# Moving every second weight-split subtraction from VectorE to GpSimd in a three-block fp32 forward pass

## The chip, the cores and the metric

The kernel runs on one core of a Trainium2 chip. The metric is device time in microseconds of one execution; the median of several runs is compared. The core has five engines that run their own instruction queues in order and meet through semaphores: TensorE (PE, matmuls; its weight loads are shown apart as PEld), VectorE (DVE), ScalarE (ACT), GpSimd (POOL) and SyncE (SP, which here only starts DMAs). SBUF is the on-chip memory of 128 partitions, PSUM the memory that TensorE writes.

## What is computed

One sequence of 256 tokens, width 1024, float32, goes through two residual blocks and a final layer. The first block has an even layer (gated linear attention with a data-dependent decay, and retention) and an odd layer (mLSTM with a causal convolution), each followed by a squared-ReLU MLP; the second is one attention and convolution layer with modulation. Cut to the main lines:

```
h = rmsnorm(x, g[0]); y = even_mixer(h, ...) or odd_mixer(h, ...)
x = x + rmsnorm(y, g[1])
x = x + rmsnorm(square(relu(rmsnorm(x, g[2]) @ w1)) @ w2, g[3])      # twice, for both layers
mod = silu(c) @ w_ada + b_ada                                       # shift, scale, gate
h = rmsnorm(x) * (1 + scale) + shift
proj = h @ w_in                                                     # 10 parts of 1024 columns
merged = sigmoid(m_attn) * ((attn * silu(g_attn)) @ w_o_attn) + sigmoid(m_conv) * (conv_part @ w_o_conv)
out = rmsnorm(x + gate * (merged @ w_out))
```

All matrix products must have nearly float32 precision.

## The kernel before

**Weight units.** All weights are streamed once from HBM in 170 units of 1 MB (128 partitions x 2048 floats), in a fixed order (`UNITS`). A unit of kind A is 256 columns of an input projection, B is 256 rows of an output projection, C (12 of them, role `ada`) is a piece of the modulation weights, which VectorE multiplies itself. Roles in order: `hf hq hi rq rk rv rgate hgate` and `out0` (even mixer), `up0`/`out1` (its MLP, with six `ada`), `mv mqk mog out2` (odd mixer), `up1`/`out3` (its MLP, with six `ada`), `aq ak av ag`, then four rounds of `cc cx cb cg`, `out4 mc ma out5 out6`.

**High and low half.** A float32 operand is taken as the sum of a rounded high half and a remainder, and a product as three matmuls: high by high, high by low, low by high. For every unit of kind A or B (158 of them, numbered by `SPLIT_OF`) ScalarE copies `raw` to the rounded `wh` (`high`, L1423), and then a subtraction writes `wl = raw - wh` (`split`, L919, recorded under the helper line L911). Activations are split in the same way into `hh`/`hl` and `yh`/`yl`; for the mixers GpSimd makes `yl` (`y_low`, L1702), for the MLPs VectorE does (`hidden_low`, L1145).

**Ring and waits.** `raw`, `wh` and `wl` have 4 slots each (`RING`). Every engine walks the same loop over u; at iteration u the split of unit u + 3 is issued (`splits_at`, L203), two at once in the iteration after the end of a phase (`ENDS`: last units of out0, out1, out2, out3, out5), where none is issued. ScalarE's `high(s)` waits for the DMA and for TensorE to have used unit s - 4; the subtraction waits for `high(s)`; SyncE refills the slot of `raw` when the subtraction is done (`wait_low`, L491); TensorE waits for both halves before unit s. Only VectorE makes the subtraction; semaphore `lo_dve` counts it.

**Other work.** VectorE evacuates part of the PSUM banks, makes the decay differences, queries and picks of the scan of `hi` to `rgate` (18 items of work, one or two per unit; GpSimd multiplies the keys, L1715), rope, the convolution taps (`conv_taps`, L1020), the gating of `hgate` and `mog`, and the norms. In `prenorm(4)` (L949) it writes `hl` of the second block in two steps each, from PSUM to SBUF and then the subtraction of `hh`. ScalarE does functions, squares and copies. GpSimd has only the 16 key products, 18 `y_low` and four memsets.

Of the kernel before, what the change touches and what calls it, by code (L numbers as in the profile page):

```python
# [17 lines left out]
F32 = mybir.dt.float32  # L18
F32R = mybir.dt.float32r
U8 = mybir.dt.uint8  # L20
ALU = mybir.AluOpType
# [21 lines left out]
RING = 4  # L43
# [124 lines left out]
SPLIT_OF = {}  # L168
# [5 lines left out]

LOW_OF = {}
for _u in range(NU):
    _by = "dve" if _u in SPLIT_OF else "ada"
    LOW_OF[_u] = (_by, 1 + sum(_b == _by for _b, _ in LOW_OF.values()))
EVAC = {"hf": "act", "hq": "act", "hi": "act", "rq": "dve", "rk": "dve", "rv": "act", "hgate": "act",
        "rgate": "act", "up0": "dve", "up1": "dve", "mqk": "dve", "mv": "act", "mog": "dve",  # L180
# [9 lines left out]
def at(role, i=0):  # L190

    return next(u for u, it in enumerate(UNITS) if it[3] == role and it[4] == i)


def last_of(role):
    return max(u for u, it in enumerate(UNITS) if it[3] == role)
# [6 lines left out]
def splits_at(u):  # L203
    if u in ENDS:
        return []
    return [s for s in ([u + AHEAD - 1] if u - 1 in ENDS else []) + [u + AHEAD] if 0 <= s < NU]


def build(nc, a, out):
    ctx = ExitStack()  # L210
    with ctx:
# [3 lines left out]
        def place(name, shape, dt, at_byte=None):  # L215
            size = int(np.prod(shape[1:])) * (1 if dt == U8 else 4)
            if at_byte is None:
                at_byte = cursor[0]
                cursor[0] += (size + 31) // 32 * 32
            return nc.alloc_sbuf_tensor_at(name, list(shape), dt, offset=at_byte)  # L220

        raw = place("raw", (P, RING, UELEMS), F32)
        wh = place("wh", (P, RING, UELEMS), F32R)
        wl = place("wl", (P, RING, UELEMS), F32R)
# [45 lines left out]
        gate_dram = nc.dram_tensor("gate_scratch", (1, D), F32, kind="Internal").ap()  # L270

        names = (
            "raw0 raw1 raw2 raw3 hi lo_dve used evac_act evac_dve "
            "d_x0 d_x1 d_small d_tables d_causal d_wg d_u d_bias d_out d_grow d_gate "
            "const d_masks masks cols colsT step_dve lo_ada mod x_ssq x_sd x_rs x_bc x_w x_n x_t hh hl hpart wk "
            "ysq yb ysd yh yl_pool yl_dve yl6 acc mturn "
# [6 lines left out]
        S = {n: ctx.enter_context(nc.semaphore("s_" + n)) for n in names}  # L283
        raw_sem = [S["raw0"], S["raw1"], S["raw2"], S["raw3"]]
# [69 lines left out]
        def items_of(u):  # L354
            return [j for j in range(len(items)) if ITEM_UNITS[j] == u]

        def decays_to(i):

            return sum(lv != 7 for _, lv in items[:i + 1])
# [25 lines left out]
        def y_pairs_before(p, mlp_too):  # L385
            return sum(PHASE_KT[q] // 2 for q in range(p) if mlp_too or q not in (1, 3))

        def y_source(p, i):

            if p == 0:  # L390
                return view(9216 + 512 * i, 512) if i < 4 else view(512 * (i - 4), 512)
            base = {2: 4096, 4: 8192, 5: 6144, 6: 0}[p]
            return view(base + 512 * i, 512)
# [8 lines left out]
        def flat2(t, i):  # L402

            return t[:, 2 * i:2 * i + 2, :].rearrange("p k t -> p (k t)")
# [8 lines left out]
        def wait_used(eng, u):  # L413
            eng.wait_ge(S["used"], u + 1)

        def split_by(u):
            return LOW_OF[u][0]
# [5 lines left out]
        def unit_src(u):  # L423
            kind, w, c0, _, _ = UNITS[u]
            src = a[w]
            if kind != "B":
                return src[:, c0:c0 + UCOLS].rearrange("(k p) c -> p k c", p=P)
            return src[c0:c0 + 2 * P, :].rearrange("(k p) c -> p k c", p=P)
# [73 lines left out]
        def _(eng):  # L502
# [303 lines left out]

            for u in range(NU):
                kind, _, _, role, i = UNITS[u]
                if role in ("up0", "mv", "up1", "aq") and i == 0:
                    x_turn(1 + ("up0", "mv", "up1", "aq").index(role))  # L810
# [888 lines left out]

        @block.gpsimd  # L1700
        def _(eng):
            def y_low(p, i):  # L1702
                eng.wait_ge(S["yh"], y_pairs_before(p, True) + i + 1)
                eng.tensor_tensor(flat2(yl, i), y_source(p, i), flat2(yh, i).bitcast(F32), ALU.subtract).then_inc(S["yl_pool"], 1)

            for u in range(-AHEAD, NU):
                role, i = UNITS[u][3:] if u >= 0 else ("", 0)
                for j in items_of(u):
                    if items[j][1] != 7:

                        half = items[j][0]
                        eng.wait_ge(S["e"], decays_to(j))
                        if j >= 2:
                            eng.wait_ge(S["smm"], j - 1)
                        eng.tensor_tensor(scr2[:, j % 2, :].rearrange("p (h t) -> p h t", h=2),  # L1715
                                          g_qk[:, 2 * half:2 * half + 2, 1, :],
                                          scr1[:, j % 2, :].rearrange("p (h t) -> p h t", h=2), ALU.mult).then_inc(S["k"], 1)
                if u < 0:
                    continue
                if u == at("hgate"):  # L1720
                    y_low(0, 0)
                    y_low(0, 1)
                if u == at("hgate", 1):
                    for j in range(2, 6):
                        y_low(0, j)
                if u == last_of("mog"):
                    for j in range(4):
                        y_low(2, j)
                if role == "cg":
                    y_low(4, i)  # L1730
                if role == "mc":
                    y_low(5, i)
# [33 lines left out]
```

## Time and profile before

| | |
|---|---|
| median of 3 runs | 1052.8 us (1046.65 to 1053.54) |
| the profiled execution | 1052.8 us, span 1050.8 us |
| granted TensorE clock, mean | 0.978 |
| TensorE busy | 1002.0 us, 95% of the span |
| VectorE busy | 675.5 us, 64% |
| ScalarE busy | 511.1 us, 49% |
| GpSimd busy | 50.5 us, 5%, 38 instructions |
| DMA | 187.48 MB, mean 178 GB/s |

The span is the time from the first to the last instruction on the core; the execution's time has a few microseconds around it. Shares are of the span. A share of busy time says little by itself here; what counts is what TensorE waits for in its gaps.

### The profile page before, as it was taken

The numbers are of one execution on the slowest core, as the hardware profiler recorded it, in microseconds if no ns is written. First come the engines' busy times: TensorE is split into PE (matmuls) and PEld (weight loads), VectorE is DVE, ScalarE is ACT, GpSimd is POOL, SyncE is SP. The second block draws the span as 40 slices with busy tenths as digits, with TensorE's granted clock in tenths as the row PEclk, the third lists the DMA queues.
The fourth block names the chain that finished last, engine by engine and source line by source line (L and its number), as shares of the span: only waits on it lengthen the run. The fifth ranks groups of instructions, "written<-read, shape, count | busy, mean of one in ns | idle before, by whom it ended". The sixth has DMA issues, their size and how long they took to land.

```text
span 1050.8 us, 16217 instructions
## 1 busy us (share of the span) xinstructions
PE 1002.0 (95%) x6914; PEld 939.2 (89%) x6914; DVE 675.5 (64%) x809; ACT 511.1 (49%) x567; POOL 50.5 (5%) x38
## 2 busy tenths in 40 slices
PE   4998999999999999989999999998999999999986
PEld 3998999799999988989789999997999999989975
DVE  5679869768666666484667766657534677645453
ACT  6543575554444446454555444456344555445432
POOL 0022312100000000000200000000000000001000
PEclk8999999999999998998999999998999999999999
DMA  9743332737767673432446876693755444456511
GB/s 319 233 153 121 121 120 81 255 126 253 249 214 235 239 229 118 137 120 91 139 152 219 274 233 216 223 236 103 241 185 176 162 160 161 161 200 206 195 41 41
DMA packets 141291, 187.48 MB, mean 178 GB/s; under 512 B 5315, under 2 KB 125604, under 8 KB 141220
## 3 DMA queue, kind: packets, MB, share of 16 engines
q1 hardware_dynamic: 141204, 186.44, 54.5%
q8 instruction: 55, 0.90, 0.4%
q14 instruction: 16, 0.13, 0.0%
q10 hardware_dynamic: 16, 0.01, 0.0%
HBM read 185.37 MB, written 1.06 MB: 177 GB/s over the span
## 4 chain that ended last, share of the span: by engine, by line
PE 50%; DVE 3%; ACT 1%; issue 1%; DVEq 0%; ACTq 0%
PE bank L504 49%; DVE wl L911 1%; ACT wh L1428 1%; DVE arena L917 0%; DVE arena L911 0%; DVE arena L914 0%; PE bank L643 0%; PE bank L796 0%; DVE hl L911 0%; DVE x L917 0%; ACT arena L1421 0%; ACT L1421 0%; DVE yl L911 0%; ACT yh L1494 0%; ACT hh L1421 0%
## 5 line engine op out<-in xcount | busy, mean ns | idle before, releaser
L911 DVE TENSOR_TENSOR wl<-raw,wh 128x2048 fp32r<-128x2048 f32 x158 | 360.5, 2289 | 231.6 <-ACT wh L1428 162.1
L504 PE MATMUL bank<-hh,wh 128*128 128x256 f32 x1312 | 375.2, 290 | 5.3 <-DVE wl L911 5.3
L504 PE MATMUL bank<-hh,wl 128*128 128x256 f32 x1312 | 369.2, 286 | 0.0
L504 PE MATMUL bank<-hl,wh 128*128 128x256 f32 x1312 | 362.6, 284 | 0.7 <-DVE hl L911 0.7
L1428 ACT CAST wh<-raw 128x2048 fp32r<-128x2048 f32 x158 | 298.4, 1906 | 119.0 <-PE bank L504 116.2
L504 PEld LDWEIGHTS bank<-hh,wh 128*128 128x128 f32 x1312 | 253.2, 195 | 6.0 <-issue 5.7
L504 PEld LDWEIGHTS bank<-hh,wl 128*128 128x128 f32 x1312 | 252.9, 195 | 0.0
L504 PEld LDWEIGHTS bank<-hl,wh 128*128 128x128 f32 x1312 | 248.5, 193 | 1.3 <-DVE hl L911 1.1
L504 PE MATMUL bank<-wh,yh 128*128 128x512 f32 x432 | 168.9, 391 | 8.0 <-DVE yl L911 3.1
L504 PE MATMUL bank<-wl,yh 128*128 128x512 f32 x432 | 168.3, 390 | 0.0
L504 PE MATMUL bank<-wh,yl 128*128 128x512 f32 x432 | 168.1, 389 | 0.0
L504 PEld LDWEIGHTS bank<-wh,yh 128*128 128x128 f32 x432 | 81.2, 188 | 26.3 <-ACT wh L1428 4.1
L504 PE MATMUL bank<-wh,hh 128*128 128x256 f32 x352 | 100.9, 291 | 0.0
L504 PE MATMUL bank<-wl,hh 128*128 128x256 f32 x352 | 99.9, 288 | 0.0
L504 PE MATMUL bank<-wh,hl 128*128 128x256 f32 x352 | 98.1, 286 | 0.0
L504 PEld LDWEIGHTS bank<-wh,yl 128*128 128x128 f32 x432 | 81.1, 188 | 17.0
L504 PEld LDWEIGHTS bank<-wl,yh 128*128 128x128 f32 x432 | 81.2, 188 | 16.0
L1421 ACT ACTIVATE work<-work 128x512 f32<-128x512 f32 x32 | 20.2, 632 | 115.2 <-DVE work L917 115.2
L1421 ACT ACTIVATE arena<-bank 128x512 f32<-128x512 f32 x52 | 31.3, 602 | 88.5 <-PE bank L504 88.5
L504 PEld LDWEIGHTS bank<-wh,hh 128*128 128x128 f32 x352 | 69.0, 198 | 0.0
L504 PEld LDWEIGHTS bank<-wl,hh 128*128 128x128 f32 x352 | 68.8, 198 | 0.0
L504 PEld LDWEIGHTS bank<-wh,hl 128*128 128x128 f32 x352 | 67.4, 195 | 0.0
(161 smaller groups left out, 765.0 us busy)
## 6 DMA issues: line engine op xcount, KB each, us to landing
raw<-in_mlp_w SPq DMA_DIRECT2D x64, 1024.0 KB, 5.6
raw<-in_w_in SPq DMA_DIRECT2D x40, 1024.0 KB, 5.1
raw<-in_ev_w_in SPq DMA_DIRECT2D x20, 1024.0 KB, 5.5
raw<-in_w_ada SPq DMA_DIRECT2D x12, 1024.0 KB, 5.1
raw<-in_od_w_in SPq DMA_DIRECT2D x12, 1024.0 KB, 5.4
raw<-in_ev_w_out SPq DMA_DIRECT2D x6, 1024.0 KB, 5.0
raw<-in_od_w_out SPq DMA_DIRECT2D x4, 1024.0 KB, 5.0
raw<-in_w_o_conv SPq DMA_DIRECT2D x4, 1024.0 KB, 4.9
```

The costliest lines, as they stand in the source:

```text
L504: return eng.matmul(o, l, r, start=start, stop=stop, skip_group_check=True)
L911: return eng.tensor_tensor(o, x, y, op)
L1421: return eng.activation(o, x, f, **more)
L1428: eng.copy(wh[:, u % RING, :], raw[:, u % RING, :]).then_inc(S["hi"], 1)
```

## The change

`LOW_OF` says which engine makes the low half of a unit, and its number in that engine's count. Units with an even number in `SPLIT_OF`, but unit 0, are given to GpSimd: 78 of 158. GpSimd gets a function `split` with the same waits and the same subtraction, and issues it in iteration u after the key products and ahead of `y_low`. VectorE leaves those units out. TensorE and SyncE wait for the count of the engine that `LOW_OF` names.

```diff
 for _u in range(NU):
-    _by = "dve" if _u in SPLIT_OF else "ada"
+    _by = "ada" if _u not in SPLIT_OF else "dve" if SPLIT_OF[_u] % 2 == 1 or _u == 0 else "pool"
     LOW_OF[_u] = (_by, 1 + sum(_b == _by for _b, _ in LOW_OF.values()))
...
-            "raw0 raw1 raw2 raw3 hi lo_dve used evac_act evac_dve "
+            "raw0 raw1 raw2 raw3 hi lo_dve lo_pool used evac_act evac_dve "
...
         @block.gpsimd
         def _(eng):
+            def split(u):
+                eng.wait_ge(raw_sem[u % RING], 16 * (u // RING + 1))
+                eng.wait_ge(S["hi"], SPLIT_OF[u] + 1)
+                if u >= RING:
+                    wait_used(eng, u - RING)
+                eng.tensor_tensor(wl[:, u % RING, :], raw[:, u % RING, :], wh[:, u % RING, :].bitcast(F32),
+                                  ALU.subtract).then_inc(S["lo_pool"], 1)
+
...
+                for s in splits_at(u):
+                    if split_by(s) == "pool":
+                        split(s)
                 if u < 0:
                     continue
                 if u == at("hgate"):
```

Since units and `SPLIT_OF` numbers run alike, GpSimd's splits fall on every second iteration: in the scan on hi1, rq1, rk1, rv1, rv3, rgate1; among the mqk units on mqk1 and mqk3; on mog3; on hgate1; and on the first of the two splits that follow the end of a phase.

## Rows read from the trace of the kernel before

**Rows 1.** The page's first part: busy time, share of the span, instructions.
```profile
PE 1002.0 (95%) x6914; PEld 939.2 (89%) x6914; DVE 675.5 (64%) x809; ACT 511.1 (49%) x567; POOL 50.5 (5%) x38
```

**Rows 2.** Timeline, ScalarE, `aq` units (start us, us, engine line op out<-in [idle before])
```profile
739.75 0.59 ACT L1619 COPY arena<-bank 128x512 f32<-128x512 f32 x1 [3.35 <-PE bank L504]
...
745.51 0.59 ACT L1619 COPY arena<-bank 128x512 f32<-128x512 f32 x1 [3.37 <-PE bank L504]
```

**Rows 3.** Groups of the page's part 5: busy, mean ns | idle before.
```profile
L911 DVE TENSOR_TENSOR wl<-raw,wh 128x2048 fp32r<-128x2048 f32 x158 | 360.5, 2289 | 231.6 <-ACT wh L1428 162.1
```

**Rows 4.** Timeline, VectorE and GpSimd together, in the scan and before out2.
```profile
53.80 0.69 DVE L911 TENSOR_TENSOR scr<-arena,scr 128x512 f32<-128x512 f32 x1 [2.80 <-ACT scr L1421]
...
53.84 1.80 POOL L1715 TENSOR_TENSOR scr<-arena,scr 128x512 f32<-128x512 f32 x1 [53.40 <-ACT scr L1421]
...
502.78 0.88 DVE L917 SCALAR_TENSOR_TENSOR arena<-arena,col 128x256 f32<-128x256 f32 x2
...
507.19 2.39 DVE L917 SCALAR_TENSOR_TENSOR arena<-arena,col 128x256 f32<-128x256 f32 x2
...
508.00 1.30 POOL L1704 TENSOR_TENSOR yl<-arena,yh 128x512 fp32r<-128x512 f32 x1 [0.21 <-ACT yh L1489]
```

**Rows 5.** Timeline, VectorE's picks from PSUM over a key product of GpSimd.
```profile
131.93 1.57 DVE L1110 COPY_PREDICATED work<-masks,bank 128x512 f32<-128x512 uint8 x2
...
132.75 1.28 POOL L1715 TENSOR_TENSOR scr<-arena,scr 128x512 f32<-128x512 f32 x1 [6.28 <-ACT scr L1421]
```

**Rows 6.** Timeline, decay differences on VectorE; scores of two items on TensorE.
```profile
74.71 0.75 DVE L911 TENSOR_TENSOR scr<-arena 128x256 f32<-128x256 f32 x2
...
78.12 0.35 PE L504 MATMUL bank<-scr,scr 128*128 128x128 f32 x1 [1.23 <-POOL scr L1715]
...
86.40 0.46 PE L504 MATMUL bank<-scr,scr 128*128 128x128 f32 x2 [1.40 <-POOL scr L1715]
```

**Rows 7.** Timeline, the convolution: VectorE's split and taps, TensorE's gap after them.
```profile
446.63 2.29 DVE L911 TENSOR_TENSOR wl<-raw,wh 128x2048 fp32r<-128x2048 f32 x1 [1.51 <-ACT wh L1428]
...
450.33 2.70 DVE L917 SCALAR_TENSOR_TENSOR arena<-arena,col 128x255 f32<-128x255 f32 x6
...
471.66 0.86 PE L504 MATMUL bank<-arena 128*128 128x256 f32 x2 [3.62 <-ACT arena L1421]
```

**Rows 8.** Timeline, mog3: ScalarE's cast and VectorE's head scales.
```profile
498.92 1.89 ACT L1428 CAST wh<-raw 128x2048 fp32r<-128x2048 f32 x1
...
502.69 0.17 DVE L911 TENSOR_TENSOR gc<-rs,gden 128x8 f32<-128x8 f32 x1
```

**Rows 9.** Timeline, start of the second MLP: VectorE's two splits, TensorE's spread.
```profile
539.58 4.49 DVE L911 TENSOR_TENSOR wl<-raw,wh 128x2048 fp32r<-128x2048 f32 x2 [0.81 <-issue]
...
544.21 0.71 PE L504 MATMUL bank<-ident,rs 128*128 128x128 f32 x4
```

**Rows 10.** Timeline, norm of the second block: ScalarE's two casts, one `hl`.
```profile
728.47 3.73 ACT L1428 CAST wh<-raw 128x2048 fp32r<-128x2048 f32 x2
...
731.14 0.43 DVE L911 TENSOR_TENSOR hl<-arena,hh 128x256 fp32r<-128x256 f32 x1
```

**Rows 11.** Timeline, last weights: ScalarE's casts, VectorE's merge, TensorE's gap.
```profile
1016.62 3.72 ACT L1428 CAST wh<-raw 128x2048 fp32r<-128x2048 f32 x2
...
1019.53 0.69 DVE L911 TENSOR_TENSOR arena<-arena 128x512 f32<-128x512 f32 x1
...
1024.77 0.47 PE L504 MATMUL bank<-wh,yh 128*128 128x512 f32 x1 [1.40 <-DVE wl L911]
```

**Rows 12.** Stretches: length, busy PE PEld DVE ACT POOL, PEclk, DMA, GB/s.
```profile
250.00:273.00 23.00, 23.00 (x152) 21.11 (x151) 15.55 (x18) 10.07 (x9) 0.00 (x0) 1.00 0.84 289
...
475.00:480.00 5.00, 5.00 (x19) 4.46 (x19) 2.46 (x5) 3.40 (x4) 0.00 (x0) 0.50 0.58 205
```

**Rows 13.** Timeline, hgate: ScalarE's cast of out0's third unit, VectorE's reciprocal.
```profile
170.52 1.91 ACT L1428 CAST wh<-raw 128x2048 fp32r<-128x2048 f32 x1
...
175.99 6.54 DVE L1199 RECIPROCAL arena<-arena 128x1024 f32<-128x1024 f32 x1
```

## The prediction

> **What bounds the kernel now.** I read the page's busy shares first, then the waits of TensorE and its timeline for gaps, then VectorE, ScalarE and GpSimd around each gap. TensorE is busy 1002.0 of 1050.8 us [rows 1]: the span is its work plus 48.8 us of idle time, and no helper engine can gain more than that, save for clock lost behind gaps. A full unit of 48 matmuls (256 columns) or 24 (512 columns) takes it 5.76 us, as the distance of two evacuations shows (739.75 to 745.51) [rows 2]. The low half of a weight unit takes VectorE 2.29 us, 158 times [rows 3], so VectorE has over half of each unit free, and the split is done three units (some 17 us) ahead of its use. In most of the kernel it hides. It matters where TensorE waits for VectorE: in the scan (gap of 1.23 us at 78.12, and more like it) [rows 6], behind the convolution taps (3.62 us at 471.66) [rows 7], and for the last weights (1.40 us at 1024.77) [rows 11].
>
> **What the change does.** Of the 158 subtractions 78 (the even ones but the first) go from VectorE to GpSimd: VectorE sheds 78 x 2.29 = 179 us. The arithmetic, the DMAs, SyncE's order and ScalarE's order stay. SyncE now waits for a GpSimd count before it refills a slot, TensorE too. The new instruction stands in GpSimd's queue behind the key products of the same unit and ahead of `y_low` of the same unit, so those queue behind its wait for `hi`.
>
> **Price of one GpSimd split.** The trace has no 2048-element operation there. Its nearest rows are those of 512 elements: an undisturbed two-input product took 1.28 us (132.75) [rows 5]. In one that ran against VectorE, the part behind VectorE's end is 53.84 + 1.80 - (53.80 + 0.69) = 1.15 us [rows 4]. Taking 1.28 - 1.15 = 0.13 as fixed, 2048 elements need 0.13 + 4 x 1.15 = 4.73 us. Bounds: wholly proportional 4 x 1.28 = 5.12; the far lower bound is VectorE's own 2.29 [rows 3]. I take 4.73, since the 512-element rows are the same kind of operation on the same engine. In the Trainium skill, GPSIMD Engine Reference, section Elementwise (side-by-side cycle accounting), a 2048-element fp32 `tensor_tensor` is given as 4497 ns against VectorE's 2293; by that estimate each new instruction would be 0.2 us shorter and my sum about 2 us smaller.
>
> **They exclude each other.** VectorE's query product (53.80, 0.69 us, two SBUF inputs) starts with GpSimd's key product, which is stretched from 1.28 to 1.80 us. The other way round: two gating operations of VectorE with two SBUF inputs take 0.88 us together (502.78), and 2.39 when GpSimd's `y_low` of 1.30 us runs at 508.00 [rows 4]. VectorE's `copy_predicated`, whose data comes from PSUM, runs over a GpSimd product and both keep their length (1.57 for two, 1.28) [rows 5]. So while a GpSimd split runs, 4.73 us long, VectorE's two-SBUF-input operations stand still, and everything queued behind them. SBUF — State Buffer, section SBUF: two separate sides, says the same of the shared pair of ports in the Trainium skill (an exclusive lock, held for the whole instruction); the trace agrees. With 78 x 4.73 = 369 us of new holding for 179 us saved, the pair of engines is worse off. I read each stage with that.
>
> *Where it hides.* In the MLP rounds (four units and one modulation unit, 23 us) VectorE is busy 15.55 us [rows 12], of which 1.4 is the two evacuations from PSUM. Now held: 14.2 - 2 x 2.29 + 2 x 4.73 = 19.1 of 23 us. It still fits, and splits and low halves have over two units (11.5 us) of lead, so 0. If GpSimd took over 6.7 us, this cover would be gone (below). Query/key/value and attention units: 0, up to 3.
>
> *Scan (53 to 150).* From one item's scores to the next TensorE needs 86.40 - 78.12 = 8.28 us, more than 5.76 + 0.8 of its own work, and it waits 1.23 and 1.40 us for the products: VectorE's queue paces [rows 6]. In a unit with a GpSimd split the three rope operations from PSUM run under it, then follow rope's add 0.69, differences 0.75, pick 0.75, query 0.69, key 1.15: 4.73 + 4.03 = 8.8, half a microsecond more, not 2.29 less. The first one (unit hi1) goes ahead of the query product: it ends at about 56.4 + 4.7 = 61.1 and makes the key product 1.7 late. 1.7 + 2 x 0.5 is 2.7, and about 0.4 for the doubled differences at rv0. In the two-item units a GpSimd split makes a chain of 4.73 + 1.42 + 2 x 1.84 = 9.8 against TensorE's 5.76 + 2 x 0.8 = 7.4; the first is covered by the retention scores, the last by a lighter unit, and of the middle one's 2.4 I charge 1.4 (0.6 to 2.4). Sum 4.5 us.
>
> *Gated output (150 to 200).* The split of out0's third unit is free to go at 170.52 + 1.91 = 172.4 [rows 13] and then holds off the gating operations before the reciprocal (175.99) by 3.3 us; VectorE sheds one split (2.2) behind it, so 1.1 late. Two units on, a VectorE split waits out the GpSimd one: another 1.2. Sum 2.3.
>
> *Opening splits of the two MLPs and of mv.* Two splits in a row take VectorE 4.49 us (539.58) and the root for the next spread is read at 544.21 by TensorE without slack [rows 9]. Now 4.73 on GpSimd, then 2.29 on VectorE: 7.0, 2.5 late at 544; with the slack of about 1.4 at 223, 1.1 there; at 411 VectorE is late anyway, 0.3. Sum 3.9.
>
> *Convolution (440 to 472).* VectorE splits (446.63), evacuates, runs taps; ScalarE's SiLU and cast follow [rows 7]. For the second and fourth mqk unit the GpSimd split starts when the cast ends, 446.6, and holds the taps (SBUF to SBUF) until 451.6: taps then 3.4, end 455.0 instead of 450.33 + 2.70 = 453.0. 2.0 late; the fourth adds 1.4. The gap of 3.62 grows by 3.4.
>
> *mog to out2.* The cast of the split that moves ends at 498.92 + 1.89 = 500.8, so GpSimd holds until 505.6 the tiny product at 502.69 that TensorE waits for [rows 8]: 2.9 late. VectorE drops 2.29 behind it and `y_low` follows; 1.4 remains at out2's end.
>
> *Norm of the second block (720 to 734).* The cast is done at 728.47 + 3.73/2 = 730.3 while three two-input `hl` operations are still due (one is at 731.14, 0.43 us) [rows 10]. GpSimd takes 730.6 to 735.3 and TensorE, which takes each of them as it comes, is 4.0 late.
>
> *Last weights (1017 to 1025).* The two casts end at 1018.5 and 1020.3. GpSimd has the first from 1018.9 to 1023.6; the add at 1019.53 and VectorE's split stand behind it, end near 1026.5 instead of 1024.6 [rows 11]. 1.7 late.
>
> *Clock.* Behind the gap at 471.66 the granted clock was 0.50 for 5 us (475 to 480), the lower level (1.2 GHz) for all of it [rows 12]. Longer gaps may lengthen that; I take 0, range 0 to 8 us.
>
> **Sum.** 4.5 + 2.3 + 3.9 + 3.4 + 1.4 + 4.0 + 1.7 = 21.2. The profiled execution is 1052.8 us (span 1050.8 and 2.0 around it) and is also the median of the three runs: **1074 us**.
>
> **Rivals.** (a) *The held operations have enough cover, or GpSimd takes much less than 4.73.* For it: outside the places named TensorE has no gap (23.00 of 23 us busy in an MLP round) [rows 12]. Against it: at 544, 732 and 1024 TensorE takes the result at once. With half of each term, 1052.8 + 10.6 = 1063; with an added time near 3.2 us, about 1056. (b) *No exclusion for the long operation* (other side): then VectorE's chain in the scan (1.23 and 1.40 us, and two gaps more of the sort), 2.3 of the 3.62 at 471 and the 1.40 at 1024 shrink: some 7 to 10 us less, 1044 [rows 6, 7, 11]. It decides if two-input operations keep 0.69 us under a GpSimd split; [rows 4] speak against it. (c) *The lock paces the MLPs.* Held time per round passes 23 us from 6.7 us per GpSimd split on; each microsecond over costs 2 per round, 28 in 14 rounds; at 7.5 us, 1074 + 22 = 1096. It would need GpSimd to be slower for long rows than for short. (d) *Clock*: gaps of 1 to 4 us in ten new places, each with a few microseconds at half rate, 1080 to 1088.
>
> **Chances.** Forecast with its own range 1065 to 1083: 0.57; (a) 0.17; (b) 0.05; (c) 0.07; (d) 0.14. The range 1058 to 1090 leaves out (b), (c) and the best of (a). About 1% is what a measurement of this kernel can tell from no change (its runs spread by 0.7%): over 1% faster 0.03, within 1% (up to 1063) 0.13, slower 0.84.
>
> **What would show it.** Right: GpSimd's `wl` group near 4.7 us, x78; VectorE's `wl` x80, near 2.29; tap, `hl` and gating operations with single times of 3 to 5 us or waits that end with GpSimd; the gap at 471 near 7 us; a new one of about 4 us at the second block's norm; no new gaps in the MLPs. Wrong: taps and `hl` as short as before (b), gaps in every MLP round (c), same gaps but lower granted clock (d). Shorter gaps than charged at all places make it (a).

## The result, and the profile after

The changed kernel took 1083.8 us (median of four runs, 1080.69 to 1086.35) against 1052.74 us for the kernel before (four runs, 1046.65 to 1053.54): ratio 1.0303, 95% interval 1.0267 to 1.0339. It is 3% slower. Over all 21 executions of the changed kernel on record, these four among them, the median is 1081.4 us (1080.06 to 1088.79). The profiled execution is one of 1081.0 us with a span of 1079.0 us, against 1050.8 before: 28.2 us more.

The page's busy line of the kernel after, and the two groups of the low-half subtraction (busy, mean ns | idle before):

```profile
PE 1002.5 (93%) x6914; PEld 937.6 (87%) x6914; DVE 662.5 (61%) x731; ACT 511.4 (47%) x567; POOL 416.8 (39%) x116
...
L1707 POOL TENSOR_TENSOR wl<-raw,wh 128x2048 fp32r<-128x2048 f32 x78 | 367.2, 4708 | 538.0 <-ACT wh L1428 525.8
L911 DVE TENSOR_TENSOR wl<-raw,wh 128x2048 fp32r<-128x2048 f32 x80 | 262.0, 3276 | 219.8 <-ACT wh L1428 168.5
```

TensorE's busy time is as in [rows 1] (+0.5 us), so the time went into its gaps. VectorE gave away 78 operations of 2.29 us, 179 us, and is only 13 us less busy: what it kept became longer. Its 80 subtractions average 3.28 us where they took 2.29 in [rows 3]. The view by tile gives shortest, median and longest in ns:

```profile
L911 DVE TENSOR_TENSOR wl<-raw,wh x80: 2277/2293/5278, 17.8 to 1050.6; 128x2048 fp32r<-128x2048 f32 x80
L1707 POOL TENSOR_TENSOR wl<-raw,wh x78: 4510/4623/6810, 20.6 to 1045.4; 128x2048 fp32r<-128x2048 f32 x78
```

Half of VectorE's subtractions still take 2.29 us; others take up to 5.28. The experiments below show that they stand still in that time while GpSimd is at work. TensorE's gaps, added over its whole timeline, are 69.7 us against 42.0, +27.7 of the 28.2. By place (the charge of the prediction beside it):

| place | after, us | before, us | more | charged |
|---|---|---|---|---|
| scan, scores (72 to 125) | 8.1 | 4.6 | 3.5 | 4.5 |
| gated output (196.78) | 4.28 | 1.92 | 2.4 | 2.3 |
| three spreads of the root (230.65, 423.73, 562.19) | 3 x 2.39 | 0, 0.79, 0 | 6.4 | 3.9 |
| last up unit of both MLPs (396.07, 729.12) | 2 x 2.18 | 0 | 4.4 | 0 |
| convolution (484.09) | 7.04 | 3.62 | 3.4 | 3.4 |
| mog to out2 (518.43, 536.15) | 3.58 | 2.06 | 1.5 | 1.4 |
| norm, second block (757.24) | 4.61 | 0.66 | 4.0 | 4.0 |
| last weights (1053.01) | 2.86 | 1.40 | 1.5 | 1.7 |
| start (6 to 22) | 13.0 | 12.3 | 0.7 | 0 |

TensorE's timeline of the kernel after at these places (start us, us, operation [idle before <- what ended it]):

```profile
196.78 0.77 PE L504 MATMUL bank<-wh,yh 128*128 128x512 f32 x1 [4.28 <-ACT wh L1428]
...
230.65 0.49 PE L504 MATMUL bank<-ident,rs 128*128 128x128 f32 x2 [2.39 <-DVE rs L947]
...
396.07 0.49 PE L504 MATMUL bank<-wh,yh 128*128 128x512 f32 x1 [2.18 <-DVE yl L911]
...
484.09 0.79 PE L504 MATMUL bank<-arena 128*128 128x256 f32 x1 [7.04 <-ACT arena L1421]
...
518.43 0.38 PE L504 MATMUL bank<-ident,gc 128*128 128x128 f32 x1 [3.26 <-DVE gc L911]
...
757.24 0.50 PE L504 MATMUL bank<-hl,wh 128*128 128x256 f32 x2 [4.20 <-DVE hl L911]
...
1053.01 0.47 PE L504 MATMUL bank<-wh,yh 128*128 128x512 f32 x1 [2.86 <-DVE wl L911]
```

No gap ends with GpSimd's own `wl`. Three in the scan end with a key product of GpSimd, but GpSimd has been idle for 2.0 us ahead of the one at 78.04, until a result that hangs on VectorE's queue; the one at 125.12 comes right behind VectorE's query products (118.29 + 6.73 = 125.02). So GpSimd is in time, and it is VectorE that comes late. What holds it is seen at each place, here the tap unit, mog3 and the second block's norm, VectorE's and GpSimd's timelines of the kernel after together:

```profile
457.06 5.02 DVE L914 TENSOR_SCALAR arena<-arena,col 128x256 f32<-128x256 f32 x2
457.16 4.76 POOL L1707 TENSOR_TENSOR wl<-raw,wh 128x2048 fp32r<-128x2048 f32 x1 [11.60 <-ACT wh L1428]
...
513.83 4.53 POOL L1707 TENSOR_TENSOR wl<-raw,wh 128x2048 fp32r<-128x2048 f32 x1 [17.89 <-ACT wh L1428]
515.58 2.79 DVE L911 TENSOR_TENSOR gc<-rs,gden 128x8 f32<-128x8 f32 x1
...
752.39 4.52 POOL L1707 TENSOR_TENSOR wl<-raw,wh 128x2048 fp32r<-128x2048 f32 x1 [23.96 <-ACT wh L1428]
752.97 4.21 DVE L911 TENSOR_TENSOR hl<-arena,hh 128x256 fp32r<-128x256 f32 x1
```

The product `gc` of eight elements per partition took 0.17 us in [rows 8] and 2.79 here: it began at 515.58 and ended at 518.37, with GpSimd's subtraction (513.83 + 4.53 = 518.36). The `hl` of 0.43 us in [rows 10] took 4.21. A held operation is recorded as a busy one, which is why VectorE's busy share hardly fell. The two tap operations of 5.02 us took 0.73 in the kernel before:

```profile
449.56 0.73 DVE L914 TENSOR_SCALAR arena<-arena,col 128x256 f32<-128x256 f32 x2
```

### The profile page after: what moved, and what is told of

The parts are those of the page before. It is cut to its first block, busy times and chain, and to the rows that moved or that the text cites. A ratio compares the mean times of both kernels' runs of the same rounds, so it can differ in the third digit from the quotient of the medians.

```text
span 1079.0 us, 16215 instructions
## 1 busy us (share of the span) xinstructions
PE 1002.5 (93%) x6914; PEld 937.6 (87%) x6914; DVE 662.5 (61%) x731; ACT 511.4 (47%) x567; POOL 416.8 (39%) x116
## 4 chain that ended last, share of the span: by engine, by line
PE 47%; DVE 4%; issue 2%; ACT 1%; DVEq 0%; ACTq 0%
PE bank L504 47%; DVE wl L911 1%; DVE yl L911 1%; DVE arena L911 1%; DVE arena L917 0%; ACT wh L1428 0%; DVE arena L914 0%; ACT hh L1421 0%; DVE gc L911 0%; PE bank L643 0%; PE bank L796 0%; ACT L1421 0%; DVE hl L911 0%; DVE x L917 0%; ACT arena L1421 0%
## 5 line engine op out<-in xcount | busy, mean ns | idle before, releaser
L1707 POOL TENSOR_TENSOR wl<-raw,wh 128x2048 fp32r<-128x2048 f32 x78 | 367.2, 4708 | 538.0 <-ACT wh L1428 525.8
L911 DVE TENSOR_TENSOR wl<-raw,wh 128x2048 fp32r<-128x2048 f32 x80 | 262.0, 3276 | 219.8 <-ACT wh L1428 168.5
```

What stands on the lines that cost most here:

```text
L911: return eng.tensor_tensor(o, x, y, op)
L1707: eng.tensor_tensor(wl[:, u % RING, :], raw[:, u % RING, :], wh[:, u % RING, :].bitcast(F32), ALU.subtract).then_inc(S["lo_pool"], 1)
```

## The experiments

All comparisons rest on one account: the span's change is the change of TensorE's gaps plus the change of its busy time, and the latter, with the same 6914 matmuls, is put down to time at the lower clock; where a comparison rests on it, the granted clock of the stretch is shown.

### The same change, away from the places named

Of GpSimd's 78 subtractions 52 stay there, and the 26 around the places of the table go back to VectorE.

```
+    _spot = _u in {8, 10, 12, 14, 16, 18, 20, 22, 24, 26, 28, 60, 62, 64, 66,
+                   72, 74, 76, 78, 80, 82, 114, 116, 118, 120, 168}
-    _by = ... "dve" if SPLIT_OF[_u] % 2 == 1 or _u == 0 else "pool"
+    _by = ... "dve" if SPLIT_OF[_u] % 2 == 1 or _u == 0 or _spot else "pool"
```

> As the changed kernel, but 26 of the 78 GpSimd splits go back to VectorE: those at the places where the changed kernel's TensorE gaps are longer (scan, hgate and out0, the first split after each phase's end, the last three of each MLP, the convolution, mog3 and out2, the norm of the second block, the last weights). 52 splits stay on GpSimd, in the middle of the MLPs and in the attention and convolution units of the second block. Theory (a few places where an exclusive hold of 4.7 us meets a VectorE operation that TensorE waits for): 1053, 1050 to 1057. Rival (each moved split costs its share, by clock, DMA or engine load, 31/78 = 0.4 us): 52 x 0.4 = 21, 1074.

1050.24 us (1044.05 to 1053.29, ten runs) against 1050.85 for the kernel before (18 runs): ratio 0.9985, interval 0.9961 to 1.0008. The gap at the taps is again the 3.62 of [rows 7], and all gaps add to 42.4 us. TensorE's timeline of this kernel:

```profile
469.95 2.48 PE L505 MATMUL bank<-arena 128*128 128x256 f32 x8 [3.62 <-ACT arena L1422]
```

So 52 subtractions of GpSimd cost nothing and gain nothing: in the MLP rounds and most projections both the held time and the freed time lie under TensorE. A cost spread over all 78 falls.

### Only the 26

```
-    _by = ... "dve" if SPLIT_OF[_u] % 2 == 1 or _u == 0 else "pool"
+    _by = ... "pool" if _spot else "dve"
```

> The other way round: only those 26 splits are on GpSimd, the other 132 on VectorE. Theory (places): nearly all of the 31 us, 1080 to 1085, with the gaps of the changed kernel: 7.0 us behind the taps, 4.2 in the norm, three of 2.4 at the spreads, two of 2.2 at the MLPs' ends. Rival (share of the number moved): 26 x 0.4 = 10, 1063.

1080.79 us (1080.48 to 1081.72, four runs), ratio 1.0281 (1.025 to 1.0312), gaps 68.0 us. A third of the moves makes nearly the whole loss: the two parts are -0.2% and +2.8% against +3.0% for all, the same within their intervals. At the first spread the gap was 0.87 where the full change has 2.39; stretches of TensorE just ahead of it (busy PE PEld DVE ACT POOL, granted clock, DMA, GB/s), the first of this kernel, the second of the full change:

```profile
220.00:225.00 5.00, 5.00 (x32) 5.00 (x31) 3.23 (x8) 5.00 (x9) 0.65 (x1) 0.69 0.00 0
```
```profile
220.00:225.00 5.00, 5.00 (x44) 5.00 (x44) 2.87 (x8) 5.00 (x7) 1.27 (x1) 1.00 0.00 0
```

Here TensorE ran at 0.69 of its full clock, came 5 x 0.31 = 1.55 us later to the spread and waited 2.39 - 0.87 = 1.52 us less. A gap is VectorE's end minus TensorE's own arrival, and the arrival depends on the clock.

### Two idle subtractions on GpSimd, in place of the move

The kernel before, with two subtractions added on GpSimd at mqk1 and mqk3 that read a constant and write memory not in use then; no other engine waits for the result, only a later operation of GpSimd itself. VectorE keeps all 158 splits.

```
+                if u in (at("mqk", 1), at("mqk", 3)):
+                    eng.wait_ge(S["hi"], SPLIT_OF[u + AHEAD] + 1)
+                    eng.tensor_tensor(yl[:, 0:8, :]..., idle_in, idle_in, ALU.subtract)...
```

> The kernel before with all 158 splits on VectorE, and two useless subtractions added: at mqk1 and mqk3 GpSimd subtracts 2048 elements of a constant tile (the 128-column identity, read 16 times, two SBUF inputs) from itself into a dead part of the low half of y, when the high half for the split is ready. Nothing waits for the first; GpSimd's own later y_low waits for both. Theory (hold): VectorE's split and taps stand still for 4.7 us each time although no result is awaited, the gap before the mqk scores grows from 3.6 to 8 to 13 us; 1058 to 1064. Rival (only the lateness of the low half that GpSimd delivers): 3.6 us and 1050 to 1054.

One execution: 1057.68 us, beside 1046.54 of the kernel before (1045.78 to 1053.41, nine runs). Around the first one on GpSimd and VectorE, and TensorE's gap:

```profile
444.70 3.60 POOL L1724 TENSOR_TENSOR yl<-ident 128x2048 fp32r<-128x2048 f32 x1 [257.17 <-ACT wh L1428]
444.71 5.74 DVE L911 TENSOR_TENSOR wl<-raw,wh 128x2048 fp32r<-128x2048 f32 x1 [1.51 <-ACT wh L1428]
...
475.73 1.65 PE L504 MATMUL bank<-arena 128*128 128x256 f32 x4 [9.59 <-ACT arena L1421]
```

VectorE's subtraction took 5.74 = 3.6 + 2.29 - 0.15 us: all of GpSimd's and then its own. No semaphore ties the two. This shows the exclusion by itself, apart from every new wait of the change: an operation whose result nobody uses makes TensorE's gap 6.0 us longer. The Trainium skill, SBUF — State Buffer, section SBUF: two separate sides, describes the SBUF port pair that the two engines share as an exclusive lock held for the whole instruction. By that rule VectorE loses the whole length whatever GpSimd computes; the trace agrees, with 5.74 us.

### Only the two mqk subtractions

```
+    _by = "ada" if _u not in SPLIT_OF else "pool" if _u in (72, 74) else "dve"
```

> Two splits alone on GpSimd (the ones issued in mqk1 and mqk3), the other 156 on VectorE. Theory (hold at the taps): the gap before the mqk scores grows from 3.6 to 7.0 us, as in the changed kernel, every other gap is as before; 3 to 5 us slower, 1055 to 1058. Rival (the gap came from lateness carried in from the scan and the MLP): the gap stays at 3.6.

One execution of 1053.98 us, beside the same 1046.54; the gap was 5.56 us, not the 7.0 expected: the expectation missed in size. VectorE was held as in the full change. GpSimd, VectorE and the gap, and then two stretches ahead of it (columns as above) of this kernel, of the kernel before, and of the full change (which is 10 us later here):

```profile
444.72 4.97 DVE L914 TENSOR_SCALAR arena<-arena,col 128x256 f32<-128x256 f32 x2
...
464.10 6.93 DVE L917 SCALAR_TENSOR_TENSOR arena<-arena,col 128x255 f32<-128x255 f32 x6
...
471.75 1.65 PE L504 MATMUL bank<-arena 128*128 128x256 f32 x4 [5.56 <-ACT arena L1421]
```
```profile
445.00:450.00 5.00, 5.00 (x29) 4.81 (x28) 4.96 (x3) 0.00 (x0) 4.54 (x1) 0.67 0.00 0
```
```profile
445.00:450.00 5.00, 5.00 (x29) 4.56 (x28) 3.45 (x5) 1.54 (x1) 0.00 (x0) 0.82 0.00 1
450.00:455.00 5.00, 5.00 (x38) 5.00 (x37) 4.30 (x12) 1.93 (x2) 0.00 (x0) 0.84 0.65 209
```
```profile
455.00:460.00 5.00, 5.00 (x36) 4.55 (x36) 4.25 (x4) 2.03 (x2) 2.84 (x1) 1.00 0.00 0
```

This kernel and the kernel before each lost 1.7 us of TensorE's time to the lower clock here (5 x 0.33; 5 x 0.18 + 5 x 0.16), the full change lost none. At equal clock the move costs 5.56 - 3.62 = 1.9 us; the other 1.5 of the 3.4 is TensorE arriving earlier.

### Only the ends of the MLPs

Six subtractions on GpSimd, three for each MLP's last rounds.

```
+    _by = "ada" if _u not in SPLIT_OF else "pool" if _u in (60, 62, 64, 114, 116, 118) else "dve"
```

> Six splits alone on GpSimd: the last three of each MLP that the changed kernel has there (issued in the units up13 or ada, up15 and out13). Theory (the low half of the last up unit is held off twice, by the split of the second unit of the next phase's queue and by the one after it): a new gap of 2.2 us before the last two out1 units, another before the last two out3 units, 4 to 6 us slower in all. Rival (these gaps need the lateness that builds up over all MLP rounds): no gap, 1050 to 1054.

One execution of 1059.25 us. Its span is 6.5 us longer than that of the kernel before, its gaps 6.3; 4 to 6 were expected. The two new gaps are there, 2.19 us at 386.73 and 2.18 at 712.12. VectorE and GpSimd ahead of the first, and then the same `yl` in the kernel before:

```profile
374.42 5.03 POOL L1707 TENSOR_TENSOR wl<-raw,wh 128x2048 fp32r<-128x2048 f32 x1 [6.00 <-ACT wh L1428]
377.58 4.02 DVE L911 TENSOR_TENSOR wl<-raw,wh 128x2048 fp32r<-128x2048 f32 x1 [2.62 <-issue]
381.24 4.79 POOL L1707 TENSOR_TENSOR wl<-raw,wh 128x2048 fp32r<-128x2048 f32 x1 [1.79 <-ACT wh L1428]
381.52 5.06 DVE L911 TENSOR_TENSOR yl<-work,yh 128x512 fp32r<-128x512 f32 x1
...
386.73 0.47 PE L504 MATMUL bank<-wh,yh 128*128 128x512 f32 x1 [2.19 <-DVE yl L911]
```
```profile
381.89 0.69 DVE L911 TENSOR_TENSOR yl<-work,yh 128x512 fp32r<-128x512 f32 x1
```

The low half of the hidden state of the last up unit, `yl`, is held twice: VectorE's split in front of it stands until 379.45, and then `yl` itself until GpSimd's next one ends at 386.0. In the kernel before it ended at 382.6 (381.89 + 0.69), and TensorE comes at 386.73 - 2.19 = 384.5: a lead of 2 us against a delay of 4. Inside the MLPs of the changed kernel there are no such gaps.

A third gap grew that GpSimd has no part in: mv's spread waits 2.27 us where it waited 0.79. VectorE's chain there, from the new `x` to the root, in the kernel before and in this one:

```profile
398.61 1.42 DVE L917 SCALAR_TENSOR_TENSOR x<-arena,rs,x 128x512 f32<-128x512 f32 x2
...
411.45 0.16 DVE L947 RECIPROCAL rs<-sd 128x2 f32<-128x2 f32 x1
```
```profile
399.61 1.42 DVE L917 SCALAR_TENSOR_TENSOR x<-arena,rs,x 128x512 f32<-128x512 f32 x2
...
412.45 0.16 DVE L947 RECIPROCAL rs<-sd 128x2 f32<-128x2 f32 x1
```

12.84 us in both. What differs is TensorE's own clock in the stretch before it, the kernel before first:

```profile
400.00:405.00 5.00, 4.99 (x30) 4.92 (x30) 4.26 (x12) 5.00 (x10) 0.00 (x0) 0.66 0.00 0
```
```profile
400.00:405.00 5.00, 4.57 (x37) 4.34 (x38) 4.26 (x11) 4.10 (x9) 0.00 (x0) 1.00 0.00 0
```

5 x 0.34 = 1.7 us earlier at the same wait is 1.5 us more of a gap, at no cost in time.

### Only the opening splits

```
+    _by = "ada" if _u not in SPLIT_OF else "pool" if _u in (28, 66, 82) else "dve"
```

> Three splits alone on GpSimd: the first of the two that follow the end of out0, out1 and out2. Theory (VectorE's second split waits 4.6 us for GpSimd's first, and the root of the norm stands behind it): gaps before the spreads of 1 to 2.4 us, 0 to 0.8 before the change; where TensorE runs at the lower clock ahead of the spread the gap is the smaller. 3 to 5 us slower in all. Rival (they need the lateness of the MLP's end): no new gaps.

One execution. The three gaps came as expected:

```profile
223.19 0.71 PE L504 MATMUL bank<-ident,rs 128*128 128x128 f32 x4 [2.38 <-DVE rs L947]
```

(the others, 2.38 and 2.40 us, at 413.70 and 542.09). The total did not: 3 to 5 us more were expected, and it was 1052.44 us beside 1052.94 of the kernel before (seven runs). Its gaps add to 50.8 us, 8.8 more, and TensorE's busy time is 992.6 us where [rows 1] have 1002.0: 9.4 us came back by the clock. Two of the three gaps are partly of the kind just seen. At mv's spread VectorE's chain is 12.93 us (400.57 to 413.50) for 12.84, so GpSimd adds 0.1. At the first spread TensorE in the kernel before read the root 1.4 us late, behind these stretches; this kernel's stand below them:

```profile
210.00:215.00 5.00, 3.47 (x19) 3.23 (x20) 4.12 (x10) 3.02 (x10) 0.00 (x0) 0.77 0.08 32
215.00:220.00 5.00, 5.00 (x40) 5.00 (x39) 4.19 (x5) 5.00 (x6) 0.00 (x0) 0.89 0.00 0
```
```profile
210.00:215.00 5.00, 4.14 (x33) 3.91 (x34) 4.22 (x11) 3.67 (x9) 0.00 (x0) 1.00 0.00 0
215.00:220.00 5.00, 5.00 (x44) 5.00 (x43) 2.40 (x3) 5.00 (x6) 3.73 (x1) 1.00 0.00 0
```

5 x 0.23 + 5 x 0.11 = 1.7 us of low clock was that slack. Why the clock stayed up in this execution isn't settled, and one execution doesn't say how often it does.

### GpSimd's subtraction in four pieces

```
-                eng.tensor_tensor(wl[:, u % RING, :], ...).then_inc(S["lo_pool"], 1)
+                for q in range(4):
+                    c = slice(512 * q, 512 * (q + 1))
+                    m = eng.tensor_tensor(wl[:, u % RING, c], raw[:, u % RING, c], ...)
+                m.then_inc(S["lo_pool"], 1)
```

> As the changed kernel, but every GpSimd split is issued as four subtractions of 512 elements, 4 x 1.28 = 5.1 us in all, later by 0.4 us than the one of 4.7. Theory (exclusive hold per instruction): a VectorE operation is held off by 1.3 us and not by 4.7. Where one VectorE operation is behind it (the three spreads, the head scales) the gaps fall by 1 to 2.5 us each; where six or eight two-input operations follow each other (taps, hl) the pieces go in between and little is won. Sum 8 to 14 us less: 1070 to 1076. Rival (TensorE or VectorE waits because the GpSimd result comes late, not because of a hold): the same or 0.4 us worse at each place, 1084 to 1088.

1066.87 us (1063.88 to 1068.79, four runs), ratio 1.0145 (1.0107 to 1.0182): half of the loss is gone, and the time is some 3 us below the range expected. GpSimd's group of this kernel, and mog3:

```profile
L1709 POOL TENSOR_TENSOR wl<-raw,wh 128x512 fp32r<-128x512 f32 x312 | 473.1, 1548 | 437.7 <-ACT wh L1428 394.6 <-issue 26.3 <-PE bank L504 16.6
```
```profile
505.29 5.15 POOL L1709 TENSOR_TENSOR wl<-raw,wh 128x512 fp32r<-128x512 f32 x4 [17.58 <-ACT wh L1428]
507.04 0.78 DVE L911 TENSOR_TENSOR gc<-rs,gden 128x8 f32<-128x8 f32 x1
```

The same work is 473 us on GpSimd instead of 367, yet the kernel is 17 us faster (14.5 against the median of all 21 executions): VectorE gets in between two pieces (`gc` 0.78 us instead of 2.79). The spread gaps fall from 2.39 to 0.3 and less, the gaps at the ends of the MLPs go, the norm's is 1.8 instead of 4.6, the taps' 6.24 instead of 7.04. New ones came as well: 2.97 us at the last weights, where TensorE waits for GpSimd's own `wl`, which took 7.57 us in its four pieces, and eight of 0.3 to 1.4 us (6.1 in all) whose cause wasn't looked into. What costs in the changed kernel is the length of one hold at a place without lead, and not the sum of the holds.

### The other half

```
-    _by = ... "dve" if SPLIT_OF[_u] % 2 == 1 or _u == 0 else "pool"
+    _by = ... "dve" if SPLIT_OF[_u] % 2 == 0 or _u == 1 else "pool"
```

> As the changed kernel, but GpSimd has the odd splits (79 without the one of unit 1) and VectorE the even ones: the same amount moved, other places. Theory (places): the three spreads lose their gaps of 2.4 us, since VectorE now makes the first of the two splits after a phase's end; the head scales (3.3 us) too, as GpSimd's split falls in mog2; the taps, the norm (one hl operation behind the split instead of three, but held as long) and the scan stay. 1064 to 1074. Rival (amount): as the changed kernel, 1079 to 1086.

1087.14 us (1083.38 to 1088.58, four runs), ratio 1.0347 (1.0307 to 1.0386). The expectation, 1064 to 1074, missed, and the time alone is near that of its rival (the amount moved), which the two runs with 52 and 26 moves speak against. It had said which old places would be spared (two spreads without a gap and 0.71 us at mog3 are indeed there) and left out the new ones, 3.57 us at 132.08, 4.19 at 199.20 and these:

```profile
422.83 1.09 PE L504 MATMUL bank<-ident,rs 128*128 128x128 f32 x4 [4.12 <-DVE rs L947]
...
534.27 0.47 PE L504 MATMUL bank<-wh,yh 128*128 128x512 f32 x1 [3.68 <-POOL wl L1707]
```

At 422.83 GpSimd's split, the second of two, began first (415.97, 4.57 us), while VectorE was still in operations fed from PSUM; VectorE's own split then took 6.32 us from 416.38. At 534.27 and at the last weights (3.57 us) TensorE waits for GpSimd's result itself, at the first of the two behind two of its subtractions in a row (11.12 us). So neither half avoids the cost.

### All splits on VectorE, but behind the unit's own work

If the order on VectorE is what matters, then the kernel before can be improved with no GpSimd at all. In nine iterations (rq, rk, mqk and the last mog) the split is put after the unit's own work, and at out6 between the two merges.

```
+        LATER = (at("rq"), at("rq", 1), at("rk"), at("rk", 1), at("mqk"), ..., last_of("mog"))
...
                     merged_low(0)
+                    low_halves(u)
                     merge(1)
...
+                if u not in LATER and u != at("out6"):
+                    low_halves(u)
...
+                if u in LATER:
+                    low_halves(u)
```

> The kernel before with all 158 splits on VectorE; in ten iterations only their place in its queue is changed: behind the unit's own work for rq, rk, mqk and the last mog unit, and ahead of the second merge for the last weights. Theory (VectorE's splits cost by where they stand in its queue, before operations that TensorE waits for, and not by their amount): the scan's gaps lose some 3.5 of 4.6 us, the gap behind the taps its 3.6, the one before out2's end 1.4, the last one 1.4; with the clock 1036 to 1044. Rival (VectorE has too much work in these stretches whatever the order): 1050 to 1054.

1040.96 us (1037.3 to 1046.7, nine runs), ratio 0.9919 (0.9893 to 0.9945) to the kernel before: faster than both. The taps no longer wait for the split:

```profile
452.40 2.70 DVE L919 SCALAR_TENSOR_TENSOR arena<-arena,col 128x255 f32<-128x255 f32 x6
455.02 2.28 DVE L913 TENSOR_TENSOR wl<-raw,wh 128x2048 fp32r<-128x2048 f32 x1
```
```profile
465.54 1.55 PE L506 MATMUL bank<-arena 128*128 128x256 f32 x8 [1.85 <-DVE arena L919]
```

The gap at the taps is 1.85 instead of 3.62 us, those of the scan are smaller (0.93, 0.48, 0.47, 1.12 and 0.54, 1.1 less in all where 3.5 were expected), and 1.40 us at the last weights is gone. The gap before out2's end is 1.20 for 1.43, where all of it was expected to go. But mv's spread waits 2.28 us, since TensorE comes to it at full clock, and 1.57 us is new at 442.86, so that all gaps add to 41.3 us, against 42.0. Nearly the whole gain of the profiled execution (span 1037.9) is in TensorE's busy time: 989.9 us for 1002.0. So the time came out as expected, but not by the sum that was expected: the gaps give 0.7 us, and the rest is fewer stretches at low clock. What keeps these away isn't settled, and that the new order does it is not shown.

### The same, with the root between the two splits

```
                     if split_by(s) == "dve":
                         split(s)
+                        if s == u + AHEAD - 1 and PRENORM.get(u) in LATE:
+                            x_root(PRENORM[u])
```

> As e4, and in the first unit of both MLPs and of mv the reciprocal of the norm stands between VectorE's two splits and not behind them. Theory (VectorE's queue order): the gap of 2.3 us before the spread in mv falls to under 1 us, else as e4: 1 to 3 us less than e4, 1036 to 1040. Rival (the root comes from ScalarE at that time anyway): as e4, 1041.

1040.77 us (1038.67 to 1042.37, six runs), ratio 0.9916 (0.9882 to 0.9949): as the one before it, and not the 1 to 3 us less that were expected. The 2.28 us gap is gone and all gaps add to 38.3 us, 3.0 less; TensorE's busy time rose to 995.0 from 989.9. Again a gap was closed and the time came back as low clock.

## Why the prediction came out as it did

It said 1074 us, with 1058 to 1090 and 0.84 for slower. The way and the cause were right, and the measured time lies in the range; 1083.8 is 31 us over the kernel before where the sum had 21.2. In the profiled executions the span grew by 28.2, the gaps by 27.7. In the prediction's order:

- **The bound.** Held: TensorE's busy time stayed, and the time is in its gaps.
- **Price of a split.** 4.73 us was charged; the median is 4.62, the shortest 4.51 and the mean, waits for VectorE included, 4.71. The 4497 ns that the Trainium skill gives (GPSIMD Engine Reference, section Elementwise, side-by-side cycle accounting) are within 0.02 us of the shortest.
- **Exclusion.** Held, and shown apart from everything else by the idle subtractions (5.74 us). It is wider than the rows had it: it also holds single-source operations (below).
- **MLP rounds at 0.** Held inside: a stretch of 23 us, five units, has no gap and VectorE's held time fits, so rival (c) fails; the 52 moves outside the places cost nothing.

```profile
262.00:285.00 23.00, 23.00 (x152) 21.11 (x151) 15.88 (x16) 9.95 (x8) 9.36 (x3) 1.00 0.72 237
```

- **The step that failed** is in the same part: "splits and low halves have over two units (11.5 us) of lead, so 0". At the last up unit of each MLP the low half of the hidden state has 2.0 us, and is held for 4. 4.4 us were charged at nothing. The lead was read from a round in the middle and not from the last one.
- **Opening splits**, 3.9 charged, 6.4 more in the gaps. As lateness of VectorE the terms were near: 0.3 charged and 0.1 measured at 411, 1.1 at 223 (2.4 less the slack of 1.4 is 1.0), 2.5 and 2.4 at 544. The other 3 us of the gaps are TensorE coming earlier than in the kernel before, at full clock.
- **Scan**, 4.5 charged, 3.5 more in the gaps: 1.8 in the one-item units, where 3.1 were charged, and 1.8 at the middle two-item unit (125.12), where 1.4 were. In time it is less, since the kernel before lost 5 x 0.34 = 1.7 us to the lower clock from 95 to 100 us and the changed one nothing: TensorE is 0.3 us later ahead of the scan and 2.0 ahead of the gated output, so 1.7 is what the scan cost. The term was too large by 2.8.
- **Gated output, mog, norm, last weights**: 2.3, 1.4, 4.0, 1.7 charged, 2.4, 1.5, 4.0, 1.5 measured (for the last, the ends that the prediction names, 1026.5 and 1024.6, are 1.9 apart and not 1.7). Here the end of GpSimd's subtraction was worked out from a cast's end, and the operation that waits was named.
- **Convolution**, 3.4 charged and 3.4 in the gap, but only 1.9 of it is VectorE's lateness (the mqk experiment). The chain was charged 1.5 too much and the clock made it up: that the two figures agree is luck.
- **Clock at 0, range 0 to 8.** TensorE's busy time is only 0.5 us higher, but the places of the low clock changed. In the scan, at two spreads and at the taps some 6 us of it went away (1.7, 3.0 and 1.5, which made gaps longer and cost no time). As much came in elsewhere, about half of it behind the gap of 4.28 us at the gated output: 5 x 0.50 + 5 x 0.18 = 3.4 us from 195 to 205, where the kernel before lost none. The stretch from 195 to 200, the kernel after first:

```profile
195.00:200.00 5.00, 3.22 (x8) 2.58 (x9) 3.69 (x2) 4.70 (x3) 3.77 (x1) 0.50 0.43 118
```
```profile
195.00:200.00 5.00, 5.00 (x24) 4.14 (x23) 3.90 (x2) 2.16 (x2) 0.00 (x0) 1.00 1.07 346
```

- **The sum of it.** Without what the clock shifted, the places give 27.1 - 3.0 - 1.5 - 1.7 = 20.9 us, and the start 0.7; the remaining 6.6 of the 28.2 are low clock at new places. So the shortfall of 7 us in the spans is the ends of the MLPs (4.4) and the clock (6.6), less what was charged too much in the scan (2.8) and the convolution (1.5), and small terms. That the terms charged too high and the terms left out half cancel is luck. The medians lie 31 us apart, since two of the four runs took 1086 us, at a mean granted clock of 0.972 against 0.976 in the profiled one.
- **Rivals.** (a) fails: five of the seven terms came near their charge; in time the scan (1.7 of 4.5) and the convolution (1.9 of 3.4) came to about half or less. (b) fails by 5.02 us for two tap operations that take 0.73 alone. (d) by its own sign, the same gaps at a lower clock, is not what happened: the gaps grew by 27.7 us and the mean granted clock went from 0.978 to 0.976. But what it described is seen behind the gated output, and it gave 1080 to 1088, where the median of the four runs lies, 0.8 us above the 1065 to 1083 that the forecast had as its own. The profiled run and the median of all 21 lie inside those.

## What to carry to other kernels

Before work goes from VectorE to GpSimd, write down for each operation that TensorE waits for how long it is done ahead of its use, at the ends of phases too and not only in the middle; where that is less than the length of one GpSimd instruction (here 4.7 us for 2048 fp32 elements), the move costs the difference, whatever the two busy shares say. If it must be moved, shorten the single instruction (four pieces halved the loss) or keep it to the stages with lead (52 of 78 were free, and gained nothing). Here another order on VectorE came out better than a second engine: with the split behind the unit's own work the kernel was 0.8% faster, though only 0.7 us of that is in TensorE's gaps and the rest is clock whose cause is open.

## What the runs showed that was not expected

- VectorE is held in operations with one SBUF source too. `tensor_scalar` of the first tap (two together 0.73 us in the kernel before) took 5.02 in the full change, and a copy of 128x128 took 4.65 us at 137.75. A reciprocal over 1024 elements isn't held by a subtraction of GpSimd: it is 6.55 us at 157.35, near the 6.54 of [rows 13], with GpSimd at work until 159.5.
- GpSimd's subtraction was 3.60 us with a repeated constant of 128 columns as its source, and 4.51 at least with two full sources, for the same 2048 elements written.
- TensorE's busy time for the same 6914 matmuls was between 989.9 and 1008.0 us over these kernels. In single executions it fell by 9.4 with the three spreads made to wait longer, and rose by 5.1 with a gap of 2.3 us closed: time at the lower of the two levels (1.2 and 2.4 GHz) weighs as much as several gaps, and a gap can be its other side. Behind the gap at the taps the clock was 0.50 for 10 us (485 to 495) in the kernel after, where [rows 12] have 5 us of it: by the stretches of 5 us the kernel after lost 6.7 us to the clock from 480 to 495 and the kernel before 5.1 from 470 to 485, for a gap twice as long.
